# A diffusion layer on eight cores: cached keys by casting DMAs, a prompt's gates among its attention segments, new values staged in z

### What does this kernel compute?

```python
proj = h @ p["w_in"]                     # h: normalized, modulated x
u, va, q, k, v, ga, gb = jnp.split(proj, IN_SPLITS, axis=-1)
a = chunk_gmlp(jax.nn.gelu(u), rmsnorm(jax.nn.gelu(va), p["g_sgu"]), p["w_s"], p["b_s"])
# prompts: own keys only; samples: cached context keys, then own keys with rotary positions
k = jnp.concatenate([ctx_k.reshape(B, S, N_HEADS_B, 2, HEAD_DIM_B), k], axis=1)
v_all = jnp.concatenate([ctx_v, v], axis=1)
s = jnp.einsum("bqhmd,bkhmd->bhmqk", qi, k) * scale
p = jax.nn.softmax(s, axis=-1)
o = jnp.einsum("bhqk,bkhe->bqhe", p[:, :, 0] - lam * p[:, :, 1], v)
o = rmsnorm(o, p["g_subln"]) * (1.0 - lam_init)
merged = jax.nn.sigmoid(ga) * (a @ p["w_a"]) + jax.nn.sigmoid(gb) * (o @ p["w_b"])
mix = merged @ p["w_o"]
x = x + g1 * rmsnorm(mix, p["g_post_mix"])
# then the modulated norm and the conv FFN; a prompt's k and v are outputs too (new_k, new_v)
```

### What was edited?

The cached keys and values come by casting DMAs on GpSimd's queue behind the first stage's other loads: keys as bfloat16 into a buffer that is free until the FFN, transposed by TensorE between P0's projections, copied by ScalarE; values straight into the layout in which they are stored. A prompt's 16 gate blocks (ga, gb) stand in its attention, one behind each segment, with two more gate buffers in z. In a prompt's attention the copy of the sums out of PSUM is dropped: VectorE works on PSUM itself with joined reciprocals, and ScalarE scales the first half. A prompt's new values are staged in z instead of tg, and VectorE's value copies come ahead of ScalarE's. Mixing stands between the key projections. Ring loads are issued at more places, the first two during the last tile of the first stage; x of the next tile is loaded during attention; the neighbour block's first key and value pieces are loaded in P1's merge.

```diff
+    zf = z[:, 0:8192].bitcast(F32)
+    zga = zf[:, 0:2048].rearrange("p (b t) -> p b t", b=4)
+    zgb = zf[:, 2048:4096].rearrange("p (b t) -> p b t", b=4)
+    nvb = zf[:, :].rearrange("p (i d) -> p i d", i=8)
...
+    ckb = h2f[0][:, 0:4096].rearrange("p (s d) -> p s d", s=4)
+    kTc = h2f[1][:, 0:4096].rearrange("p (h t) -> p h t", h=NH)
...
-    BX = [nc.alloc_psum_tensor("B%d" % i, [128, 512], F32) for i in range(4)]
-    PB = [S[0][:, 0:512], S[0][:, 512:1024], S[1][:, 0:512], S[1][:, 512:1024]] + [b[:, :] for b in BX]
+    BX = [nc.alloc_psum_tensor("B%d" % i, [128, 1024], F32) for i in range(2)]
+    PB = [b[:, 512 * i:512 * (i + 1)] for b in S + BX for i in range(2)]
+    osum = BX[0][:, :].rearrange("p (s e) -> p s e", s=2)[:, :, 0:258].rearrange("p s (m e) -> p s m e", m=2)[:, :, :, 128]
...
-    for kt in range(4):
-        add_x("ck", kt)
-        add_x("cv", kt)
...
-    conv_order = [("in", g) for g in (2, 3, 0, 1)]
+    conv_order = [("in", g) for g in (2, 3, 0, 1, 8, 10, 9, 11)]
     for g in range(2):
...
+            if t is P0:
+                cached()
...
+        def cached():
+
+            w.wait_ge("ckl", 16)
+            for kt in range(4):
+                n("tick")
+                bank(("ck", kt), "cke", kt + 1)
+                for h in range(NH):
+                    i = e.transpose(out=PT[psb["ck", kt]][:, h, :], in_=ckb[:, kt, h * 128:(h + 1) * 128], identity=ident[:])
+                i.then_inc(sem["ctr"], 1)
 
...
+        def gates(t):
+
+            for g, name, key, blk in GATES:
+                if blk == 0:
+                    wv, i = wload(("in", key + g))
+                k = n(name)
+                pb = fbank((name, k), name, k + 1)
+                proj(wv, blk, pb, hT).then_inc(sem["p_" + name], 1)
+                if blk == 3:
+                    wdone(i, "p_" + name, w.at(name))
+                yield
+
+        def prompt_attention(t):
+            a0, m = t["a0"], t["m"]
+            ticks["att", m] = w.at("tick")
+            w.wait_ge("qmv", 128 * (m + 1))
+            w.wait_ge("kmv", 128 * (m + 1))
+
+            def scores(i):
+                h, a, k = t["steps"][i]
+                P = (a0 + i) % 2
+                for mm in range(2):
+                    take(2 * P + mm, "pT", a0 + i + 1)
...
+            def values(i):
+                h, a, k = t["steps"][i]
+                F = 2 * i + t["F0"]
+                for s in range(2):
+                    take(4 + s, "fo", F + s + 1)
...
+            filled = gates(t)
+            scores(0)
+            scores(1)
+            for i in range(NP):
+                n("tick")
+                ticks["step", m, i] = w.at("tick")
+                if i + 2 < NP:
+                    scores(i + 2)
+                values(i)
+                if i >= 2:
+                    turn(t, i - 2)
+                next(filled)
+
...
+        def prompt_merge(t, nxt):
+            Tn, m = t["T"], t["m"]
+            ticks["merge", m] = w.at("tick")
+            half = nxt["nt"] // 2
+            for g in range(2):
+                wv, i = wload(("wa", g))
+                w.wait_ge("aT", 4 * (m + 1))
+                for blk in range(4):
+                    k = n("wa")
+                    pb = bank(("wa", k), "ma", k + 1)
+                    proj(wv, blk, pb, uT, 4).then_inc(sem["p_wa"], 1)
+                wdone(i, "p_wa", w.at("wa"))
+                if g == 0:
+                    for q in range(NP - 2, NP):
+                        turn(t, q)
+                else:
+                    for s in range(half):
+                        trans()
+                wv, i = wload(("wb", g))
+                w.wait_ge("bT", w.at("bt"))
+                for blk in range(4):
+                    k = n("wb")
+                    pb = bank(("wb", k), "mb", k + 1)
+                    proj(wv, blk, pb, bT).then_inc(sem["p_wb"], 1)
+                wdone(i, "p_wb", w.at("wb"))
+            ticks["pre", nxt["m"]] = w.at("tick")
+            for s in range(half, nxt["nt"]):
+                trans()
+            outward(t)
+
...
+                for kt in range(4):
+                    w.wait_ge("ctr", kt + 1)
+                    e.activation(out=kTc[:, :, kt * 128:(kt + 1) * 128], in_=PT[psb["ck", kt]][:, :, :], func=AF.Copy).then_inc(sem["cke"], 1)
...
-                        w.wait_ge("p_vt", k + 1)
-                        w.wait_ge("nks%d" % g, 128 * t["f"] + 64)
-                        e.activation(out=nkb[:, g * 4 + s, :], in_=PB[psb["vt", k]], func=AF.Copy).then_inc(sem["vout"], 1)
+                        w.wait_ge("vp", k + 1)
+                        w.wait_ge("nvs%d" % g, 64 * t["f"])
+                        e.activation(out=nvb[:, g * 4 + s, :], in_=PB[psb["vt", 8 * NS1 + k]], func=AF.Copy).then_inc(sem["vout"], 1)
...
+        def gate(t, x):
+            g, name, key, blk = GATES[x]
+            k = n(name)
+            store = {("ga", 0): "nks0", ("gb", 0): "nks1", ("ga", 1): "nvs0", ("gb", 1): "nvs1"}[name, g]
+            w.wait_ge(store, 64 * (t["f"] + 1))
+            w.wait_ge("p_" + name, k + 1)
+            e.activation(out=gbuf[name, g][:, blk, :], in_=PB[psb[name, k]], func=AF.Tanh, scale=0.5).then_inc(sem[name], 1)
+
+        def prompt_attention(t):
+            for i in range(NP + 1):
+                if i < NP:
+                    weigh(t, i)
+                if i:
+                    for s in range(2):
+                        F = 2 * (i - 1) + s + t["F0"]
+                        c = 16 + 8 * (F % 4)
+                        w.wait_ge("frc", F + 2 - s)
+                        if F >= 4:
+                            w.wait_ge("bo", F - 3)
+                        e.activation(out=ov[F % 4][:, 0:128], in_=PB[4 + s][:, 0:128], func=AF.Identity, scale=st[:, c:c + 1]).then_inc(sem["fm"], 1)
+                    gate(t, i - 1)
 
...
+        def prompt_outputs(t, q):
+
+            F = 2 * q + t["F0"]
+            c = 16 + 8 * (F % 4)
+            sv = st[:, c:c + 16].rearrange("p (s k) -> p s k", s=2)
+            w.wait_ge("av", t["a0"] + q + 1)
+            if F >= 4:
+                w.wait_ge("bo", F - 2)
+            e.reciprocal(out=sv[:, :, 0:2], in_=osum).then_inc(sem["frc"], 2)
+            w.wait_ge("frc", F + 2)
+            e.tensor_scalar(out=sv[:, :, 2:3], in0=sv[:, :, 1:2], scalar1=lams[:, 5:6], scalar2=None, op0=ALU.mult).then_inc(sem["fl"], 2)
+            if q:
+                scaled(t, q - 1)
+            w.wait_ge("fl", F + 2)
+            for s in range(2):
+                v = ov[(F + s) % 4]
+                w.wait_ge("fm", F + s + 1)
+                e.scalar_tensor_tensor(out=v[:, 129:257], in0=PB[4 + s][:, 129:257], scalar=sv[:, s, 2:3], in1=v[:, 0:128], op0=ALU.mult,
+                                       op1=ALU.add).then_inc(sem["fo"], 1)
+            for s in range(2):
+                powers(t, F + s)
+
+        def prompt_attention(t):
+            for i in range(NP + 1):
+                if i < NP:
+                    prompt_outputs(t, i)
+                else:
+                    scaled(t, NP - 1)
+                if 2 <= i < NP:
+                    turned(t, i - 2)
+
...
+                gated_a(t, 0, tga)
+                for q in range(NP - 2, NP):
+                    turned(t, q)
+                gated_b(t, 0, tga, tgb)
+                gated_a(t, 1, zga)
+                for s in range(2, nxt["nt"]):
+                    normed(("pre", nxt["m"], s))
+                for s in range(nxt["nt"] // 2):
+                    evac(hT, s, scA, 0, nxt["ci"], [norm_release(nxt["m"])])
+                gated_b(t, 1, zga, zgb)
+                for s in range(nxt["nt"] // 2, nxt["nt"]):
+                    evac(hT, s, scA, 0, nxt["ci"], [norm_release(nxt["m"])])
+                return outward(t)
...
+        w.wait_ge("p_ada", 11)
+        e.dma_start(out=ckb, in_=ck.rearrange("(s p) n -> p s n", p=128)).then_inc(sem["ckl"], 16)
+        w.wait_ge("vst1", 16 * (NS1 // 2))
+        for s in range(4):
+            e.dma_start(out=vloc[1][:, :, s, 0:128], in_=cv[s * 128:(s + 1) * 128, :].rearrange("p (h e) -> p h e", h=NH)).then_inc(sem["cvl"], 16)
...
-        def weights(tick):
-
-            while w.at("w") < len(wkeys):
+        def weights(tick, limit=10 ** 9):
+
+            while w.at("w") < min(limit, len(wkeys)):
...
-                    w.wait_ge("p_vt", 8 * NS1)
                     w.wait_ge("cvk", 64)
+                    if i < 2:
+                        w.wait_ge("p_qk", 8 * NS1 - 4 + 4 * i)
+                    else:
+                        w.wait_ge("p_vt", 8 * NS1 - 4 + 4 * (i - 2))
...
+        def prompt_keys(t):
+            m = t["m"]
+            weights(ticks["in", 0, m])
+            if m == 0:
+                w.wait_ge("cvl", 64)
+                e.dma_start(out=Vscr[:, :, 0:4, :].rearrange("h p s e -> p h s e"), in_=vloc[1]).then_inc(sem["vst1"], 16)
+            weights(ticks["in", 1, m])
+            if m == 0:
+                w.wait_ge("cke", 4)
```

(130 more changed lines are left out.)

264 lines of the change are left out of this document (131 added, 133 removed).

### What does the profiler show before the change?

The page is one execution under the profiler, slowest core; times in us unless marked ns, Lnnn a source line. Parts: engine busy times, 40 slices in busy tenths (PEclk is TensorE's granted clock), DMA queues, the critical chain, the costliest instruction groups (busy, mean ns, idle before and its releaser), DMA issues.

```text
span 3264.0 us, 70255 instructions; the slowest of 8 cores (3228.9 to 3264.0 us)
## 1 busy us (share of the span) xinstructions
PE 2811.5 (86%) x24388; PEld 1561.5 (48%) x24388; DVE 1438.8 (44%) x3634; ACT 1854.8 (57%) x2705; POOL 548.9 (17%) x1095
## 2 busy tenths in 40 slices
PE   2699884976777899999899989899999899997998
PEld 1344432433354555554555544555554555553443
DVE  2444417427413455225455225444325455324654
ACT  1334313322274788873888863787773788872222
POOL 2334304104102100012000012000002111011111
PEclk9898895986898999999999999999999899998999
DMA  9999759999766333355233245233246323235453
GB/s 194 201 206 218 174 172 154 202 228 111 219 223 229 113 115 119 99 180 187 79 112 124 99 165 188 76 102 116 82 134 226 108 92 128 84 115 182 146 200 123
DMA packets 188618, 491.64 MB, mean 151 GB/s; under 512 B 16240, under 2 KB 101232, under 8 KB 164464
## 3 DMA queue, kind: packets, MB, share of 16 engines
q1 hardware_dynamic: 129488, 439.43, 41.3%
q0 software_dynamic: 58784, 47.71, 12.0%
HBM read 468.33 MB, written 88.75 MB: 171 GB/s over the span
## 4 chain that ended last, share of the span: by engine, by line
PE 68%; DMA 7%; issue 7%; DVE 7%; ACT 6%; SPq 3%; POOL 2%; DVEq 0%; ACTq 0%; POOLq 0%
PE B L496 15%; PE B L578 9%; PE S L475 9%; PE B L355 7%; PE S L355 7%; PE B L652 5%; PE S L361 5%; PE B L361 4%; ACT pTf L854 3%; DMA xb<-xs 3%; DMA ring<-Wscr 2%; PE S L578 2%; PE S L634 1%; PE B L634 1%; SPq L1710 1%
## 5 line engine op out<-in xcount | busy, mean ns | idle before, releaser
L854 ACT ACTIVATE pTf<-S 128x1024 bf16<-128x1024 f32 (+1 forms) x1328 | 1224.6, 977 | 262.1 <-PE S L475 257.4
L496 PE MATMUL B<-KV,pTf 128*128 128x129 bf16 x10048 | 716.6, 225 | 10.7 <-DVE ov L1177 6.3
L496 PEld LDWEIGHTS B<-KV,pTf 128*128 128x128 bf16 x10048 | 595.5, 99 | 156.1 <-issue 149.5
L475 PE MATMUL S<-qT,KV 64*128 64x256 bf16 (+1 forms) x5312 | 444.2, 273 | 110.1 <-ACT pTf L854 79.1
L578 PE MATMUL B<-h2f,ring 128*128 128x512 bf16 x1760 | 443.9, 383 | 22.5 <-DVE z L1310 21.0
L475 PEld LDWEIGHTS S<-qT,KV 64*128 64x128 bf16 x5312 | 188.8, 95 | 414.7 <-issue 385.4
L1474 POOL TENSOR_SCALAR st<-st 128x1 f32<-128x1 f32 x356 | 91.2, 256 | 1633.7 <-DVE ov L1200 1254.2
L578 PEld LDWEIGHTS B<-h2f,ring 128*128 128x128 bf16 x1760 | 158.6, 98 | 156.3 <-issue 27.2
L355 PE MATMUL B<-hT,ring 128*128 128x512 bf16 (+1 forms) x968 | 212.4, 379 | 24.0 <-DMA ring<-Wscr 12.0
L1476 POOL TENSOR_TENSOR st<-st,mhalf 128x1 f32<-128x1 f32 x356 | 220.7, 620 | 53.7 <-POOL st L1474 1.3
L355 PE MATMUL S<-hT,ring 128*128 128x512 bf16 (+1 forms) x984 | 207.8, 370 | 0.9 <-DMA ring<-Wscr 0.9
(11 more groups left out here) (186 smaller groups left out, 3247.4 us busy)
## 6 DMA issues: line engine op xcount, KB each, us to landing
ring<-Wscr SPq DMA_DIRECT2D x182, 1024.0 KB, 6.0
KV<-Vscr SPq DMA_DIRECT2D x120, 390.0 KB, 4.0
KV<-Kscr SPq DMA_DIRECT2D x120, 384.0 KB, 3.3
xb<-xs SPq DMA_DIRECT2D x66, 512.0 KB, 8.9
X1scr<-xb SPq DMA_DIRECT2D x24, 512.0 KB, 8.2
xb<-X1scr SPq DMA_DIRECT2D x24, 512.0 KB, 6.9
Wscr<-w_up POOLq DMA_DIRECT2D x22, 512.0 KB, 21.6
Vscr<-KV SPq DMA_DIRECT2D x9, 1040.0 KB, 21.0
```

Of the source, the lines that this page charges most:

```text
L475: j = e.matmul(out=PB[2 * P + mm][:, kt * Tq:(kt + 1) * Tq], lhsT=K[r, c0 + kt * 128:c0 + kt * 128 + 128], rhs=qT[r, h, a * Tq:(a + 1) * T ...
L496: j = e.matmul(out=PB[4 + s][:, mm * 129:(mm + 1) * 129], lhsT=pT[(a0 + i) % 4][:, mm, kt * Tq + s * 128:kt * Tq + s * 128 + 128], rhs=V, ...
L854: e.activation(out=pT[x % 4][:, :, 0:2 * Tq], in_=S[x % 2][:, :].rearrange("p (m c) -> p m c", m=2)[:, :, 0:2 * Tq], func=AF.Exp, scale=0. ...
```

### How long did it take before?

| what | value |
| --- | --- |
| times of 3 runs | 3256.82, 3543.07, 3580.17 us (median 3543.07) |
| time of the profiled execution | 3265.56 us |
| its span on the slowest core | 3264.0 us |
| spans of the 8 cores | 3228.9 to 3264.0 us |
| mean granted TensorE clock | 0.932 to 0.943 of full speed |
| TensorE matmul busy (PE) | 2811.5 us, 86% |
| ScalarE busy (ACT) | 1854.8 us, 57% |
| VectorE busy (DVE) | 1438.8 us, 44% |
| bytes moved by DMA | 491.64 MB, mean 151 GB/s |

### Did it help?

Run time went down by 2.8%.

The changed kernel is faster: against the kernel before, run on the same chip, the ratio of the times is 0.9716, 95% interval 0.9677 to 0.9755, so 2.8% less. Its runs took 3169.41 and 3173.17 us; those of before took 3256.82 and 3278.17 us. The profiled execution took 3169.41 us, 96 us less than the 3265.56 us of the one before, where 143 us less had been forecast.

The account below looks back on a forecast made before the run. In the touched stages TensorE was not the limit: transfers bound the start, VectorE and its handovers the segments. Savings of 20 + 100 + 28 = 148 us, less 5 us, from 3265.6 us gave 3122 us, 8 times in 10 between 3070 and 3195.

Parts of the forecast that it names:

- The direction: Whole kernel: faster by over 2% chance 0.86, within 2% 0.10, slower by over 2% 0.04.
- the largest term: Both prompts' attention: segments and gates take 59 us instead of 109 us per prompt, saving 50 us each, 100 us together.
- The waits for transfers: Prompt merges and neighbour block: earlier ring loads save about 28 of 47 us (16.21, 18.26 and 13.01 us).
- The start: First stage: first projections wait 25.84 us for x rows; cached keys and values leaving that queue save 20 us.
- this squeeze: Casts fitting into a shorter time: 5 us taken back; at worst conv FFN weight casts hold up the ring, ending at 3340 us.
- Everything behind the neighbour block: All stages after the neighbour block, some 2,270 us, stay as they are.

### Why was the prediction wrong?

The direction held, and so did the largest term. But the kernel saved 96 us in the profiled execution instead of 143 us, and took 3169.4 us instead of 3122 us. On average of the cores it saved 94 us. The waits for transfers, which were to shrink by 28 us, grew, and that is most of the shortfall.

- Main cause of the gain: TensorE now computes a prompt's 16 gate blocks in the time in which it stood idle between the attention segments. The prediction gave 59 us instead of 109 us to the segments and gates of a prompt. Measured was 57.9 us in P0 and 58.9 us in P1 from the last projection to the merge's first product (w_a), 49.5 and 49.4 us less than before, so this term was right. With the gate blocks put back behind the segments P0 and P1 were 26.1 and 21.2 us longer, the neighbour block 24.7 us shorter, and the whole kernel about 24 us slower. The rest of each prompt's saving is the entry: scores now follow the last projection at once, where on average 19 and 22 us had passed, and a segment takes 3.3 us instead of 3.5 us. Which part of the change frees the entry was not tried.
- The prediction left the projections and merges of the prompts as they were. P0's projections became 5.7 us longer and P1's 2.4 us, since transposes of cached keys and the mixing moved among them, and P1's merge 9.0 us. So P0 and P1 saved 43.9 and 38.0 us, not 50 us each.
- The start: 20 us forecast, 25 us measured (mean start of P0, 396.2 to 371.2 us). The size was nearly right, but for a reason read wrongly, and that is luck. The prediction took it that the first projections waited 25.84 us for x. They had run since 76 us; TensorE's hole was one of 22.83 us, for the second tile's x. The hole went, but the waits for normalized x in that stage fell only from 35.6 to 28.3 us; the rest came from shorter waits for transfers (13.1 to 6.4 us), less busy time (7.7 us) and a first projection 3.0 us earlier.
- The step that failed is the term for the waits for transfers, 16.21 and 18.26 us for weights in the merges and 13.01 us for values in the neighbour block: "earlier issues of the ring loads should save about 28 of these 47 us; the DMA engines stay full". It was wrong twice. First, these 47 us are durations of transfers on the chain and not waits: TensorE stood idle behind them for only 3.34, 7.89 and 9.98 us, so 21.2 us was all that could be saved there, less than the forecast 28 us. Second, the waits grew. In P0, P1 and the neighbour block together TensorE's waits that a transfer ended went from 25.5 to 57.9 us (mean of the cores), the wait for weights in P1's merge from 7.89 to 12.83 us on the slowest core, and the neighbour block became 11.2 us longer. What the earlier issues do by themselves was not tried.
- Main cause of the shortfall: the casts of the FFN's weights keep the DMA engines busy until about 844 us (mean of the cores), before and after the change. Before, they were done when the neighbour block began, at 853 us on average; now the block starts 107 us earlier and shares the DMA engines with them until its middle. Without these casts the changed kernel was 40 to 46 us faster and P1 and the neighbour block together 43 us shorter, while the kernel before gained only 17 us from the same cut. The prediction had named this squeeze and took 5 us for it; the two savings, 46 and 17 us by the ratios, differ by 29 us.
- The Trainium skill, in "DMA: Bandwidth & Descriptors", section "SWDGE vs HWDGE vs iDMA", says that casting transfers have to be issued from GpSimd, and that its queue and SyncE's feed the same engines, which take turns between them. The runs agree: with GpSimd's FFN casts cut, TensorE's waits for SyncE's transfers between P1's merge and the end of the neighbour block's attention fell from 47.3 to 4.8 us.
- Everything behind the neighbour block was to stay as it is; it took 2217.3 us before and 2219.4 us after.

### What carries over to other kernels?

When a change shortens stages that run beside a background stream of transfers, first read when that stream ends. Here it ended at the same time before and after, though its last transfer was issued some 90 us earlier, and whatever now came before that end shared the DMA engines with it. Saved time was then taken back in the stage that slid under the stream, here the neighbour block with its small moves and its pieces of keys and values. A second lesson is on reading: the duration of a transfer on the chain is no wait. What a faster transfer can save is at most the idle time of the engine behind it, 21.2 us and not 47 us here. Matmul work that depends on nothing near is best put where TensorE waits for another engine: with the 16 gate blocks among them the segments took 3.3 us each, without them 3.4 us, and behind them the blocks made P0 26.1 us longer.

### What did the runs show of the hardware?

The granted clock was not expected to matter so much inside a segment. With the gate blocks behind the segments TensorE ran these at 0.50 (10.97 of 20 us busy) and a group of eight value matmuls took 1.02 us; with the gate blocks among them the clock was 1.00 (17.29 of 20 us busy) and the same group took 0.61 us. TensorE's idle time before such a group was 1.65 us on average in the first case and 0.30 us in the second, so a gate block of 1.9 us was paid for mostly by idle time and for the rest by the faster matmuls around it. The busy times of the first case (columns as above):

```profile
480.00:500.00 20.00, 10.97 (x89) 7.09 (x88) 12.99 (x67) 9.24 (x18) 12.25 (x28) 0.50 1.02 148
```

That a segment takes the same time in both is partly chance. VectorE was busy for only 13 of 20 us in either, so it is the handovers that count and not its work. These are VectorE's rows from the reciprocal that follows a group of value matmuls to `ov`, which releases the next group, with the gate blocks among the segments and then with them behind:

```profile
482.53 0.18 DVE L1343 RECIPROCAL st<-B 128x4 f32<-128x4 f32 x1 [0.32 <-PE B L523]
...
484.44 0.61 DVE L1352 SCALAR_TENSOR_TENSOR ov<-B,st,ov 128x128 f32<-128x128 f32 x2
```

```profile
484.11 0.18 DVE L1344 RECIPROCAL st<-B 128x4 f32<-128x4 f32 x1 [0.72 <-PE B L523]
...
485.44 0.61 DVE L1353 SCALAR_TENSOR_TENSOR ov<-B,st,ov 128x128 f32<-128x128 f32 x2
```

On average this part took 2.41 us with the gate blocks among the segments and 2.03 us without them, 0.38 us more, while the value matmuls in the same loop took 0.41 us less.

Small transfers suffered most when the casts were in flight: the neighbour block's eight moves of 32 KB into qT took a median of 2.3 us to land before and 18.9 us after the change. Without the FFN casts the changed kernel needed 1.9 to 2.1 us for them again, by core.

```profile
qT<-bT SPq DMA_DIRECT2D x8, 32.0 KB, 18.9
```
